# Output projections in plain fp32 in place of three fp32r passes, in a two-layer decoder trunk on one core

### What does this kernel compute?

```python
for layer in range(DEPTH):                       # DEPTH = 2
    z = rms_norm(h, mix_norm_g[layer])
    if layer % 2 == 0:
        p = z @ ev_w_in[j]                       # (256, 2048) @ (2048, 4096)
        ...
        ya = pool_mixer(xa, ev_pool_w[j], ev_pool_scale[j])
        yb = bg * causal_dwconv(cg * hb, ev_conv_w[j])
        mix = jnp.concatenate([ya, yb], axis=-1) @ ev_w_out[j]   # (256, 2048) @ (2048, 2048)
    else:
        p = z @ od_w_in[j]
        ...
        yc = spatial_gating(u, v, ...)
        yd = conformer_conv(a, g, ...)
        mix = jnp.concatenate([yc, yd], axis=-1) @ od_w_out[j]
    h = h + mix
    h = h + peer_ffn(rms_norm(h, ffn_norm_g[layer]), ...)        # 128 experts of 2048 per token, gathered
```

### What does the change do?

The weights of the output projections are no longer rounded and split. The DMA loads a part into one of the eight `raw` slots when TensorE has used the part before it there, and TensorE multiplies it in fp32 by the fp32 input of the projection, one matmul where there were three. ScalarE, GpSimd and VectorE no longer make the rounded values and remainders for this stage. The pooling result goes to an fp32 tile `y_pool`; the other inputs are read from `proj`. The query weights wait for TensorE's count. The diff, cut to its core:

```diff
@@ -42,6 +42,7 @@
 SPLIT_GROUPS = IN_GROUPS + OUT_GROUPS
 PARTS = SPLIT_GROUPS * QUARTERS
 Q_PARTS = Q_GROUPS * QUARTERS
+SPLIT = IN_GROUPS * QUARTERS
 ROUNDS = PARTS // RAW + 1
 BANKS = IN_GROUPS + Q_GROUPS
 WINDOWS = (2, 4, 8, 16)
...
@@ -79,8 +80,7 @@
 
         h = sb("h", [P, BLOCKS, D])
         with ExitStack() as early:
-            y_high = early.enter_context(nc.sbuf_tensor("y_high", [P, CH, SEQ], F32R))
-            y_low = early.enter_context(nc.sbuf_tensor("y_low", [P, CH, SEQ], F32R))
+            y_pool = early.enter_context(nc.sbuf_tensor("y_pool", [P, CH, SEQ], F32))
         xn = sb("xn", [P, BLOCKS, D])
         scale = [xn[:, b, 0:P] for b in range(BLOCKS)]
         with ExitStack() as early:
...
@@ -360,16 +359,19 @@
                             else:
                                 after = [j for j in range(row + 1, TOPK) if j not in DVE_ROWS]
                                 sp.wait_ge(v_free, L * SLOTS_FREED_V - len(after))
-                        load_part(m % RAW, L * PARTS + m, win[:, 4 * q:4 * q + 4, at:at + WCOLS])
+                        load_part(m % RAW, L * SPLIT + m, win[:, 4 * q:4 * q + 4, at:at + WCOLS])
                         if m == RAW - 1:
                             load_small()
 
                 for first, n in ROW_ORDER[L]:
-                    with sp.Fori(0, CH // (RAW // 2)) as i:
-                        for m in range(RAW):
-                            load_part(m, i * RAW + (L * PARTS + IN_GROUPS * QUARTERS + 2 * n + m),
-                                      wout[:, bass.ds(i * (RAW // 2) + (first + m // 2), 1),
-                                           (m % 2) * PART:(m % 2 + 1) * PART])
+                    for m in range(2 * n, 2 * (n + CH)):
+                        if m < RAW:
+                            sp.wait_ge(low_done, (L + 1) * SPLIT + m + 1)
+                        else:
+                            sp.wait_ge(pair_free, PAIRS + L * PARTS + SPLIT + m - RAW + 1)
+                        k = first + m // 2 - n
+                        sp.dma_start(raw[:, m % RAW, :], wout[:, k, (m % 2) * PART:(m % 2 + 1) * PART])\
+                          .then_inc(raw_in[m % RAW], 16)
                     if n == 0:
                         if L:
                             sp.wait_ge(sgu_out, CH // 2)
...
@@ -380,10 +382,10 @@
                 for m in range(Q_GROUPS * QUARTERS):
                     t, q = divmod(m, QUARTERS)
                     if m < RAW:
-                        sp.wait_ge(low_done, (L + 1) * PARTS + m + 1)
+                        sp.wait_ge(pair_free, PAIRS + (L + 1) * PARTS - RAW + m + 1)
                         arrived = raw_in[m]
                     else:
-                        sp.wait_ge(pair_free, PAIRS + (L + 1) * PARTS - PAIRS + m % PAIRS + 1)
+                        sp.wait_ge(pair_free, PAIRS + L * PARTS + SPLIT - PAIRS + m % PAIRS + 1)
                         arrived = query_in[(m - RAW) // QUARTERS]
                     sp.dma_start(w_query[:, m, :].rearrange("p (k c) -> p k c", c=WCOLS),
                                  wq[:, 4 * q:4 * q + 4, t * WCOLS:(t + 1) * WCOLS]).then_inc(arrived, 16)
...
@@ -423,15 +425,15 @@
             def low_halves(L):
 
                 for m in range(RAW):
-                    low_half(m, L * PARTS + m)
+                    low_half(m, L * SPLIT + m)
                     if L and m == QUARTERS:
 
                         pool.wait_ge(sgu_in, 32)
                         g.affine_select(out=sguraw, in_=sguraw, compare_op=ALU.is_ge, fill=0.0, base=0,
                                         pattern=[[0, HEADS], [-1, P]], channel_multiplier=1).then_inc(sgu_masked, 1)
-                with pool.Fori(1, PARTS // RAW) as i:
+                with pool.Fori(1, SPLIT // RAW) as i:
                     for m in range(RAW):
-                        low_half(m, i * RAW + (L * PARTS + m))
+                        low_half(m, i * RAW + (L * SPLIT + m))
 
             def gather_u(L, i, hd, j):
 
...
@@ -641,28 +643,30 @@
 
                 chunks = [first + c for first, _ in ROW_ORDER[L] for c in range(CH)]
                 for n2, k in enumerate(chunks):
-                    if n2 == 0 and L == 0:
-                        pe.wait_ge(y_split, len(WINDOWS))
-                    pe.wait_ge(y_split, CH * L + n2 // 2 + 1)
-                    if n2 < CH:
-                        y = (y_high[:, n2, :], y_low[:, n2, :])
+                    if L == 0 and n2 < CH:
+                        pe.wait_ge(y_pooled, n2 // 2 + 1)
+                        y = y_pool[:, n2, :]
+                    elif L == 0:
+                        y = proj[:, k, :]
+                    elif n2 < CH:
+                        pe.wait_ge(gn_out, n2 + 1)
+                        y = proj[:, CH + n2, :]
                     else:
-                        y = (zT_high[:, k, :], zT_low[:, k, :])
+                        pe.wait_ge(sgu_out, k // 2 + 1)
+                        y = proj[:, 2 * CH + k, :]
                     for half in range(2):
                         n = 2 * n2 + half
                         if n2 == 0:
                             pe.wait_ge(tile_out, 4 + BANKS * L + IN_GROUPS - 2 + 2 * half)
                             if L:
                                 pe.wait_ge(sgu_out, 2 + 2 * half)
-                        pe.wait_ge(low_done, RAW + L * PARTS + IN_GROUPS * QUARTERS + n + 1)
+                        pe.wait_ge(raw_in[n % RAW], 16 * (L * ROUNDS + SPLIT // RAW + n // RAW + 1))
                         for b in range(BLOCKS):
                             bs = slice(b * P, (b + 1) * P)
                             for q in range(2):
                                 cs = slice(q * BANK, (q + 1) * BANK)
-                                last = three_passes(ps[:, 4 * b + 2 * half + q, :],
-                                                    (y[0][:, bs], y[1][:, bs]),
-                                                    (w_high[:, n % PAIRS, cs], w_low[:, n % PAIRS, cs]),
-                                                    start=(n2 == 0), stop=(n2 == KD - 1))
+                                last = mm(ps[:, 4 * b + 2 * half + q, :], y[:, bs], raw[:, n % RAW, cs],
+                                          start=(n2 == 0), stop=(n2 == KD - 1))
                             if b == 0 and n == 2 * KD - 1:
                                 last.then_inc(projected, 1)
                         last.then_inc(pair_free, 1)
...
@@ -896,32 +893,24 @@
                             a(proj[:, bass.ds(i * CH + (CH + 2 * t), 2), :],
                               ps[:, t, :].rearrange("p (c t) -> p c t", c=2), ACT.Copy).then_inc(tile_out, 1)
                     for t in range(4):
-                        high_group(L, 12 + t + 1, (t + 1) % 2)
+                        if t < 3:
+                            high_group(L, 12 + t + 1, (t + 1) % 2)
                         if t:
                             continue
                         for gr in range(len(WINDOWS)):
                             act.wait_ge(pool_mixed, gr + 1)
                             for dd in range(2):
                                 c = 2 * gr + dd
-                                last = a(y_high[:, c, :], ps[:, 4 + gr, dd * SEQ:(dd + 1) * SEQ], ACT.Copy,
+                                last = a(y_pool[:, c, :], ps[:, 4 + gr, dd * SEQ:(dd + 1) * SEQ], ACT.Copy,
                                          scale=colA[:, ROWS_SCALE + c:ROWS_SCALE + c + 1])
-                            last.then_inc(y_rounded, 1)
-                    act.wait_ge(pair_free, used + IN_GROUPS * QUARTERS)
-                    for c2 in range(CH // 2):
-                        act.wait_ge(tile_out, 4 + 12 + c2 + 1)
-                        a(zT_high[:, CH + 2 * c2:CH + 2 * c2 + 2, :], proj[:, CH + 2 * c2:CH + 2 * c2 + 2, :],
-                          ACT.Copy).then_inc(y_rounded, 1)
+                            last.then_inc(y_pooled, 1)
                 else:
                     for group in range(IN_GROUPS):
                         if group < IN_GROUPS - 1:
                             high_group(L, group + 1, (group + 1) % 2, between={13: group_squares}.get(group))
                         else:
-                            high_part(L, IN_GROUPS, 0, 0)
                             group_output(range(CH // 2, CH))
-                            high_part(L, IN_GROUPS, 0, 1)
-                            group_rounded()
                             gelu_table()
-                            high_part(L, IN_GROUPS, 0, 2)
                         done = used + (group + 1) * QUARTERS
                         t = group % 4
                         if group < 8:
...
@@ -947,14 +936,6 @@
                             group_roots()
                         if group == 14:
                             group_output(range(CH // 2))
-                    high_part(L, IN_GROUPS, 0, 3)
-                    for c2 in range(CH // 2):
-                        act.wait_ge(sgu_out, c2 + 1)
```

(35 more changed lines are left out.)

### What does the profiler show before the change?

One profiled execution on the slowest core, in us unless ns is written; L12 is line 12 of the kernel. 1 busy time (PEld: TensorE's weight loads), 2 busy tenths in 40 slices (PEclk: granted clock), 3 DMA queues, 4 the chain that ended last, 5 costly groups with the idle time before them and its releaser, 6 DMA issues.

```text
span 3249.6 us, 29322 instructions
## 1 busy us (share of the span) xinstructions
PE 2524.0 (78%) x8799; PEld 1454.3 (45%) x8803; DVE 1831.7 (56%) x2780; ACT 592.1 (18%) x1124; POOL 1446.4 (45%) x1229
## 2 busy tenths in 40 slices
PE   8999777777777777777699997777777777777775
PEld 8997633333333333333399875333333333333332
DVE  6522665555555555555567527555555555555545
ACT  4443211111111111110154631111111111111101
POOL 7875343333343333333288753433333433333332
PEclk9999888888888888888899998888888888888888
DMA  7655899999999999999976559999999999999998
GB/s 238 185 182 182 362 415 422 422 422 422 422 422 422 422 422 422 422 422 422 380 225 184 171 193 371 422 422 421 422 422 422 422 422 421 422 422 422 422 422 343
DMA packets 249613, 1203.91 MB, mean 370 GB/s; under 512 B 24405, under 2 KB 108741, under 8 KB 117829
## 3 DMA queue, kind: packets, MB, share of 16 engines
q0 software_dynamic: 147456, 1073.81, 79.6%
q1 hardware_dynamic: 102084, 129.18, 12.5%
HBM read 1200.81 MB, written 2.10 MB: 370 GB/s over the span
## 4 chain that ended last, share of the span: by engine, by line
DMA 58%; PE 28%; issue 8%; DVE 4%; ACT 1%; POOL 0%; POOLq 0%; DVEq 0%; SPq 0%; ACTq 0%
DMA proj<-in_peer_u,experts 57%; PE ps L747 8%; PE ps L520 5%; PE ps L522 5%; PE ps L521 5%; PE ps L682 3%; DVE proj L1360 3%; PE ps L514 1%; DVE proj L1233 0%; PE ps L675 0%; DVE dots L1360 0%; ACT xn L774 0%; POOL vring L462 0%; DMA h<-in_x 0%; PE ps L581 0%
## 5 line engine op out<-in xcount | busy, mean ns | idle before, releaser
L747 PE MATMUL ps<-vring,scratch 128*128 128x512 f32 x3936 | 1771.1, 612 | 683.8 <-ACT scratch L987 676.7
L1360 DVE CUSTOM_DVE_ANT_0 proj<-proj,ps 128x2048 f32<-128x2048 f32 x480 | 1098.0, 2288 | 935.7 <-DMA proj<-in_peer_u,experts 934.7
L747 PEld LDWEIGHTS ps<-vring,scratch 128*128 128x128 f32 x3936 | 770.4, 197 | 1684.2 <-issue 1638.1
L441 POOL DMA_INDIRECT proj<-in_peer_u,experts x512 | 482.1, 942 | 1142.9 <-DVE dots L1360 892.8
L462 POOL DMA_INDIRECT vring<-in_peer_v,experts x504 | 479.5, 951 | 481.2 <-PE ps L747 290.9
L420 POOL TENSOR_TENSOR w_low<-raw,w_high 128x1024 fp32r<-128x1024 f32 x192 | 471.7, 2463 | 127.4 <-ACT w_high L811 126.8
L811 ACT ACTIVATE w_high<-raw 128x1024 fp32r<-128x1024 f32 x192 | 203.9, 1064 | 285.3 <-PE ps L522 285.2
L520 PE MATMUL ps<-zT_high,w_high 128*128 128x256 f32 x896 | 254.9, 285 | 0.0
L521 PE MATMUL ps<-zT_low,w_high 128*128 128x256 f32 x896 | 253.5, 283 | 0.0
L522 PE MATMUL ps<-zT_high,w_low 128*128 128x256 f32 x896 | 253.5, 283 | 0.0
L974 ACT ACTIVATE expo<-below 128x16 f32<-128x16 f32 x32 | 6.9, 215 | 922.3 <-DVE below L1300 922.3
(11 more groups left out here) (178 smaller groups left out, 1594.5 us busy)
## 6 DMA issues: line engine op xcount, KB each, us to landing
raw<-in_ev_w_in SPq DMA_DIRECT2D x64, 512.0 KB, 3.7
raw<-in_od_w_in SPq DMA_DIRECT2D x64, 512.0 KB, 3.7
raw<-in_ev_w_out SPq DMA_DIRECT2D x32, 512.0 KB, 4.3
vring<-in_peer_w_q SPq DMA_DIRECT2D x32, 512.0 KB, 4.8
raw<-in_od_w_out SPq DMA_DIRECT2D x32, 512.0 KB, 4.2
proj<-in_peer_u,experts POOLq DMA_INDIRECT x512, 16.7
vring<-in_peer_v,experts POOLq DMA_INDIRECT x504, 17.9
h<-in_x SPq DMA_DIRECT2D x2, 1024.0 KB, 6.0
```

The costliest lines, as they stand in the source:

```text
L441: g.indirect_dma_start(out=uslot[j % USLOTS], out_offset=None, in_=peer_u.rearrange("l e d -> (l e) d"), in_offset=bass.IndirectOffsetOnAx ...
L747: last = mm(ps[:, 4 * b + q, :], diag[:, j, :], row[:, q * BANK:(q + 1) * BANK], start=False, stop=False)
L1360: v.tensor_tensor_reduce(out=slot, in0=slot, in1=tokens, scale=1.0, scalar=0.0, op0=ALU.mult, op1=ALU.add, accum_out=dots[:, j:j + 1]).the ...
```

### What were the times without the change?

| | before |
|---|---|
| median of 3 runs | 3251.43 us (3251.38 to 3251.74) |
| profiled execution's own time | 3251.64 us |
| its span, first to last instruction | 3249.6 us |
| mean granted TensorE clock | 0.890 of full speed |
| busy: TensorE, its weight loads | 2524.0 us (78%), 1454.3 us (45%) |
| busy: VectorE, ScalarE, GpSimd | 1831.7, 592.1, 1446.4 us |
| DMA | 1203.91 MB, mean 370 GB/s |
| first output projection | 214.7 to 301.6 us |
| second output projection | 1834 to 1919 us |

### Faster or slower?

New time over old: 1.0161, so slower.

| | before | after |
|---|---|---|
| median of 4 runs each, side by side | 3251.4 us | 3303.19 us (3302.18 to 3304.68) |
| ratio after / before | | 1.0161, 95% interval 1.0145 to 1.0176 |
| profiled execution's own time, span | 3251.64, 3249.6 us | 3302.18, 3300.1 us |
| TensorE / GpSimd / ScalarE busy | 2524.0 / 1446.4 / 592.1 us | 2570.8 / 1291.6 / 518.6 us |
| mean granted clock | 0.890 | 0.891 |

What follows compares the result with a forecast made beforehand. TensorE was taken to bound the output projections; one fp32 matmul per tile instead of three passes adds 44 us over both layers, less about 1 us of waits at the head, giving 3294 us, range 3284 to 3310 us.

Steps and rivals of the forecast that it cites:

- TensorE bounds the output projection: First output projection, 214.73 to 300.21 us: TensorE's matmuls run gapless, one every 0.23 us; freeing ScalarE and GpSimd removes no limit.
- DMA did not limit it either: Output projections: a layer's weights are 32 parts, each taking TensorE 2.7 us before the change, so DMA is not the limit.
- One plain fp32 matmul costs more than three fp32r passes: Output projections: 0.85 us against 0.68 us per 128x512 tile, 128 tiles a layer, adding 22 us a layer, 44 us in all.
- The waits at the head of the stage go, about 1 us: Head of the output projection: waits, 0.9 us in the second layer, about 1 us in all, stand against the added time.
- The expert stage cannot absorb the delay: Expert stage after the projections: it begins only after routing, so it cannot absorb the delay; no size given.
- The rival, an fp32 matmul at the price of the three passes: Output projections: fp32 matmul with changing weights costs only 0.68 us, giving 3250 us; chance of within 0.2% was 0.03.
- a lower clock: Other side of the forecast: a lower clock under fp32 would give over 3310 us; no separate chance given.
- The query weights: Query weights loading into the raw parts' space wait for TensorE's last part, are used some 15 us later; no stall expected.

### Why was the prediction right in direction and range, and low by 9 us?

The forecast was 3294 us, 44 us more for two projections less about 1 us for the waits at their head, in a range of 3284 to 3310 us. Measured were 3303.19 us after 3251.4 us before.

**TensorE bounds the output projection: right.** With the split work of this stage taken away and the three passes kept, TensorE still began 90 matmuls in 20 us, as before, and the addition after the first projection began at 300.74 us where it had begun at 300.48 us. That took 74 us of work from ScalarE and 151 us from GpSimd and gave back nothing within the stage. DMA did not limit it either: with the whole change its engines were busy for 0.60 of a 20 us window in the first projection.

**One plain fp32 matmul costs more than three fp32r passes: right, and this is the main cause of the outcome.** A 128x512 tile costs 0.859 us in plain fp32, as two instructions of 0.429 us, and 0.681 us in three passes of 0.227 us, both at the full granted clock. The forecast took 0.85 us against 0.68 us, from another fp32 matmul of the same shape in the expert stage; that was 2 us too little over both layers. 128 tiles and two layers times 0.178 us make 45.6 us. With only the matmul exchanged, and all rounding and splitting kept, the kernel took 3296.63 us, 44.8 us more than before. The Trainium skill ("FP8 and Floating Point Precision", "TensorE Precision Notes") states that true fp32 makes four passes through the array. The traces nearly agree: 0.859 us is 3.8 times the 0.227 us of one fp32r pass.

**The waits at the head of the stage go, about 1 us: right.** Ahead of the second projection's first matmuls TensorE was idle for 0.9 us before and is not idle now. The first projection ends 22.5 us later than before, the second starts 21.3 us later and itself takes 21.7 us more, so 1.2 us were gained between the two. With the split work alone taken away it was 1.0 us.

**The expert stage cannot absorb the delay: true, but the sum took the stage as unchanged, and that was the step that failed.** The sum had no term for it, and it measured 7.5 us in the second layer. With the 2 us of the matmul's price it accounts for the 9 us. The code of VectorE's expert loops is the same, but 20 instructions went away ahead of it. At both jumps back of the first expert loop of the second layer VectorE stood still for 5.8 us and, a few instructions later, for 2.4 us, and the DMA queue of instructions moved 19 packets in that stage where it had moved 9. A kernel that kept the old matmuls and had the shorter VectorE code showed the same stalls and took 3259.35 us, 7.5 us over the kernel before; the changed kernel with 20 idle writes put back in VectorE's stream had no such stall, 9 packets, and took 3293.50 us. That this is half a microsecond from the forecast is in part luck, as the matmul's price was 2 us low. With the matmul alone exchanged the stage started as late, and there were no stalls. The stalls sum up to 16.5 us of VectorE and cost 7.5 us of time: VectorE waited 491.6 us for gathered rows in this stage, where it waited 501.4 us with the 20 writes put back and 501.2 us with the matmul alone exchanged, so nearly 10 us of the stalls took the place of waits that it has anyway.

What exactly in the position counts was not tried: the kernels run had the 20 instructions, had none of them, or had 20 others in their place. The Trainium skill ("Runtime: NRT & Kernel Launch", "Instruction fetch mechanics") states that most engines hold two pages of code of 16 KiB each, fetched in order, and that a jump to a place outside them waits for the page. The runs agree in kind, with a stall right after the jump and three and two instruction packets in the 16 us around the two stalls, where the kernel before had none; that this loop spans a third page in one case and not in the other, no run here shows.

**The rival, an fp32 matmul at the price of the three passes, did not happen,** and neither did a lower clock: it was 1.00 in the windows of both projections, and its mean was 0.891 after 0.890. The query weights, whose slots now come free later, held nobody up: after the change TensorE has no wait for a DMA in the query projection, and the 14.20 us of query matmuls on the chain are 14.20 us still. The forecast had them used some 15 us after TensorE's last part; the first were used about 8 us after it (332.65 us), which left less room than it thought and was still enough.

### What carries over to other kernels?

Count passes by their measured price, not by their number: one matmul for three is a loss when the one costs 0.859 us and the three 0.681 us, and work taken from engines that hide under TensorE paid nothing here beyond 1 us at the stage's head. A shorter instruction stream can cost time too, here 7.5 us: after removing instructions ahead of a long loop, look for waits by "issue" at the loop's jump back and for more packets in the instruction queues, and try the kernel with a few idle instructions put back.

### What did the runs show of the hardware?

Plain fp32 matmuls follow one another without a gap for 108.17 us at the full granted clock, although the profile shows a weight load of 190 ns for every instruction: the loads hide under steps of 0.429 us. And 20 idle writes in VectorE's code, ahead of the loop that stalled, moved this kernel by 9.7 us, 0.3%, more than the spread of the changed kernel's own four runs (2.5 us).
